# State-space operators prepared in another order, and weight casts at other counts, in a streaming encoder block on eight cores

**Trace summary.** How to read it: one execution, slowest core, us unless ns; L and a number is a source line. 1 busy time by engine, 2 the same in 40 slices (tenths; PEclk the granted TensorE clock), 3 DMA queues, 4 the chain that set the end, 5 groups by cost and what they waited for, 6 DMA issues and landing times.

```text
span 2593.5 us, 37489 instructions; the slowest of 8 cores (2574.9 to 2593.5 us)
## 1 busy us (share of the span) xinstructions
PE 2384.9 (92%) x12916; PEld 1090.1 (42%) x12916; DVE 1287.0 (50%) x2355; ACT 994.8 (38%) x1457; POOL 241.7 (9%) x206
## 2 busy tenths in 40 slices
PE   4677879779979999999999999999999999999997
PEld 1243434333434444444444444444444444444443
DVE  2663464452554535554374636554464635364334
ACT  4433333233333524254243524253243424253443
POOL 0000010000200301030000300030100200030130
PEclk8789989889989999999999999999999999999998
DMA  8969766797995476537654476536654566446452
GB/s 275 290 206 245 209 182 184 171 190 186 238 216 179 146 255 241 176 128 231 205 215 173 158 251 237 187 129 222 228 198 160 176 212 230 162 153 193 153 166 98
DMA packets 108071, 509.27 MB, mean 196 GB/s; under 512 B 12144, under 2 KB 12528, under 8 KB 72432
## 3 DMA queue, kind: packets, MB, share of 16 engines
q1 hardware_dynamic: 78336, 429.14, 50.0%
q0 software_dynamic: 8096, 24.77, 6.9%
q10 hardware_dynamic: 21456, 52.96, 6.1%
HBM read 473.41 MB, written 80.74 MB: 214 GB/s over the span
## 4 chain that ended last, share of the span: by engine, by line
PE 80%; DMA 12%; DVE 4%; issue 1%; ACT 1%; SPq 1%; DVEq 0%; POOL 0%; ACTq 0%; POOLq 0%
PE psum L452 41%; PE psum L465 21%; PE psum L427 8%; DMA sb_wslots<-wscratch 7%; PE psum L580 4%; DMA sb_hT<-wpack 4%; PE psum L596 2%; PE psum L416 1%; DMA sb_yT<-x 1%; DVE sb_R L1422 1%; DVE sb_R L1757 1%; ACT sb_wslots L1051 1%; DMA sb_pooled<-s5c 0%; DVE sb_sqF L1422 0%; DVE sb_hid L1422 0%
## 5 line engine op out<-in xcount | busy, mean ns | idle before, releaser
L452 PE MATMUL psum<-sb_hnF,sb_wslots 128*128 128x512 bf16 x5632 | 1289.0, 386 | 55.8 <-DMA sb_wslots<-wscratch 33.0
L452 PEld LDWEIGHTS psum<-sb_hnF,sb_wslots 128*128 128x128 bf16 x5632 | 552.5, 99 | 736.5 <-issue 104.7
L465 PE MATMUL psum<-sb_hid,sb_wslots 128*128 128x512 bf16 x2816 | 614.4, 380 | 3.4 <-DMA sb_wslots<-wscratch 3.3
L1422 DVE TENSOR_TENSOR sb_hid<-sb_silu_t,psum 128x512 bf16<-128x512 f32 x352 | 241.6, 686 | 695.7 <-PE psum L452 511.3
L465 PEld LDWEIGHTS psum<-sb_hid,sb_wslots 128*128 128x128 bf16 x2816 | 275.4, 98 | 337.1 <-issue 7.1
L957 ACT ACTIVATE sb_silu_t<-psum 128x512 f32<-128x512 f32 x352 | 210.1, 597 | 376.6 <-PE psum L452 367.7
L935 ACT ACTIVATE sb_sqF<-sb_hT 128x512 bf16<-128x512 f32 x200 | 122.7, 627 | 514.6 <-DVE sb_hT L1478 510.0
L1478 DVE SCALAR_TENSOR_TENSOR sb_hT<-psum,sb_hT 128x512 f32<-128x512 f32 x128 | 88.5, 691 | 428.4 <-PE psum L465 428.4
L427 PE MATMUL psum<-sb_hnM,sb_wslots 128*128 128x512 bf16 x744 | 170.0, 382 | 18.7 <-DMA sb_wslots<-wscratch 14.6
L2152 POOL TENSOR_TENSOR sb_R<-sb_R,sb_rstdE 128x512 f32<-128x512 f32 x56 | 82.0, 1465 | 1040.5 <-DVE sb_R L1667 1040.5
L1422 DVE TENSOR_TENSOR sb_sqF<-sb_sqF 128x512 bf16<-128x512 bf16 x234 | 111.6, 481 | 19.7 <-ACT sb_sqF L935 8.4
(11 more groups left out here) (137 smaller groups left out, 1673.3 us busy)
## 6 DMA issues: line engine op xcount, KB each, us to landing
sb_wslots<-wscratch SPq DMA_DIRECT2D x211, 1024.0 KB, 5.6
sb_wslots<-wscratch SPq DMA_DIRECT2D x120, 704.0 KB, 5.0
sb_yT<-x SPq DMA_DIRECT2D x96, 256.0 KB, 8.1
sb_hT<-wpack SPq DMA_DIRECT2D x17, 1024.0 KB, 14.4
out<-sb_hT ACTq DMA_DIRECT2D x64, 256.0 KB, 4.0
wscratch<-wpack POOLq DMA_DIRECT2D x15, 1024.0 KB, 21.9
sb_hT<-x ACTq DMA_DIRECT2D x56, 256.0 KB, 6.3
kept_h<-sb_hT SPq DMA_DIRECT2D x7, 2048.0 KB, 12.1
```

What stands on the lines that cost most here:

```text
L452: ins = pe.matmul(up_bank(m, second), lhsT=slot_of(blk)[:, o:o + 128], rhs=hnF[:, k, :], start=k == 0, stop=k == 7)
L465: ins = pe.matmul(dn_bank(dt_), lhsT=slot_of(blk)[:, k * 128:(k + 1) * 128], rhs=hid[:, k, :], start=k == 0, stop=k == NM - 1)
L1422: return dve.tensor_tensor(out=o, in0=a, in1=b, op=op)
```

**Timings so far.**

| | us |
|---|---|
| median of 3 runs | 2603.41 (2600.12 to 2606.54) |
| profiled execution, its own time | 2595.01 |
| its span on the slowest core (core 6) | 2593.5 |
| spans of the other cores | 2574.9 to 2592.3 |

**Computes.**

```python
h = x
h = h + 0.5 * swiglu(rmsnorm(h, g1), w1, w3, w2)          # first network, 1024 -> 2816 -> 1024
z = rmsnorm(h, gm) @ w_in
y_ssm  = s5_mixer(z[:, :512], ...)                        # 32 groups of 16 channels, 64 complex states each
y_pool = pool_mixer(z[:, 512:], ...)                      # causal means over 2, 4, 8, 16 positions
h = h + concat(rmsnorm(y_ssm), rmsnorm(y_pool)) @ w_out
h = h + 0.5 * swiglu(rmsnorm(h, g2), v1, v3, v2)          # second network
h = h + sigmoid(rmsnorm(h, gg) @ w_gate) * rmsnorm(p @ w_proj, gp)
return rmsnorm(h, gf)
```

**Change tried.** On PE the transposes go four maps to a bank: 8 banks `("PT", g4)` for 32 `("PT", g)`. They begin at piece 8 (12 before) and take four pieces; the sum for window 1 (`sum_x(1)`) goes among them; the products `R` begin at piece 17 (20 before), two a piece. ACT reads a bank of four maps with one copy, ahead of its cast at pieces 8 to 11. On DVE the small powers take two pieces for six; the doublings `L` = 1 to 8 take one piece, 16 goes behind the scaled maps, 32 behind the `R`; the scaled maps take one quarter a piece (two before), at pieces 12 to 15 (18 and 19 before); the norms of window 1 start at piece 22, one a piece. On POOL the casts get other counts: glu, wout0 and wout1 go from 44, 50, 56 to 60, 64, 70, f2_up0 goes behind `x_squares(2)`, and the rest is spread otherwise; f2_dn4 goes behind `x_squares(3)`.

```diff
@@ PE prologue
-                for _ in range(10):
-                    yield
-                sum_x(1)
-                yield
-                yield
+                for _ in range(8):
+                    yield
                 pe.wait_ge(pro_dve, 4)
-                for g in range(32):
...
-                    key = ("PT", g)
+                for g4 in range(8):
+                    key = ("PT", g4)
                     begin(key)
-                    pe.transpose(bank(key)[:, 0:64], Pr[hs, gp, :], ident[hs, hs])
-                    pe.transpose(bank(key)[:, 64:128], Pi[hs, gp, :], ident[hs, hs]).then_inc(m_full, 1)
-                    if g % 6 == 5 or g == 31:
+                    for g in range(4 * g4, 4 * g4 + 4):
...
+                        pe.transpose(bank(key)[:, o:o + 64], Pr[hs, gp, :], ident[hs, hs])
+                        ins = pe.transpose(bank(key)[:, o + 64:o + 128], Pi[hs, gp, :], ident[hs, hs])
+                    ins.then_inc(m_full, 1)
+                    if g4 == 5:
+                        sum_x(1)
+                    if g4 % 2 == 1:
                         yield
-                yield
-                yield
+                for _ in range(5):
+                    yield
                 pe.wait_ge(pro_dve, 5)
...
-                    if g4 in (0, 1, 3, 5):
+                    if g4 in (1, 3, 5):
                         yield
@@ ACT prologue
+                    if 8 <= s <= 11:
+                        for g4 in (2 * s - 16, 2 * s - 15):
+                            read_out(("PT", g4), PT[:, 4 * g4:4 * g4 + 4, :], bank(("PT", g4)).rearrange("p (g x) -> p g x", g=4))
...
-                    elif 12 <= s <= 17:
-                        for g in range(6 * s - 72, min(6 * s - 66, 32)):
-                            read_out(("PT", g), PT[:, g, :], bank(("PT", g))[:, 0:128])
@@ DVE prologue
-                for L in (1, 2, 4, 8, 16, 32):
+                def e_table(L):
...
-                    if L in (4, 16, 32):
-                        yield
-                dve.wait_ge(*full(("PT", 31)))
+                for L in (1, 2, 4, 8):
+                    e_table(L)
+                yield
+                dve.wait_ge(*full(("PT", 7)))
                 for g4 in range(4):
...
-                    if g4 % 2 == 1:
-                        yield
+                    yield
+                e_table(16)
+                yield
                 for g4 in range(8):
...
-                    if g4 in (0, 1, 3, 5, 7):
-                        if g4 > 1:
-                            x_norm(1, (g4 - 3) // 2)
+                    if g4 % 2 == 1:
                         yield
                 dve.wait_ge(rt_ready, 32)
+                e_table(32)
...
-                for k in (4, 5, 6, 7):
-                    yield
+                for k in range(8):
                     x_norm(1, k)
+                    yield
@@ POOL
-            casts_behind((44, "glu"), (50, "wout0"), (56, "wout1"), (62, "f2_up0"))
+            casts_behind((60, "glu"), (64, "wout0"), (70, "wout1"))
             x_squares(2)
-            casts_behind((78, "f2_up1"), (88, "f2_up2"), (98, "f2_up3"), *[(82 + 6 * j, "f2_up%d" % j) for j in range(4, 11)],
-                         (145, "proj"), (148, "f2_dn0"), (152, "f2_dn1"), (156, "f2_dn2"), (158, "f2_dn3"), (160, "f2_dn4"))
+            casts_behind(*[(74 + 5 * j, "f2_up%d" % j) for j in range(6)], *[(64 + 7 * j, "f2_up%d" % j) for j in range(6, 11)],
+                         (137, "proj"), (141, "f2_dn0"), (146, "f2_dn1"), (151, "f2_dn2"), (158, "f2_dn3"))
...
-                    casts_behind((174, "f2_dn5"), (176, "f2_dn6"), (178, "f2_dn7"), (182, "gate0"), (186, "gate1"))
+                    casts_behind((170, "f2_dn4"), (174, "f2_dn5"), (178, "f2_dn6"), (182, "f2_dn7"), (186, "gate0"), (190, "gate1"))
```

More of the change, by code:

```diff
@@ L149, in build_program @@
     number_x(1)
-    number(*[("PT", g) for g in range(32)])
+    number(*[("PT", g4) for g4 in range(8)])
     number(*[("R", g4) for g4 in range(8)])
@@ L615, in chunk_state @@
                         pe.wait_ge(rt_ready, 32)
-                        for g in (29, 30, 31):
-                            pe.wait_ge(*freed(("PT", g)))
+                        for g4 in (5, 6, 7):
+                            pe.wait_ge(*freed(("PT", g4)))
                     for gb in range(2):
@@ L658, in prologue @@
             def prologue():
-                for _ in range(10):
+                for _ in range(8):
                     yield
-                sum_x(1)
-                yield
-                yield
                 pe.wait_ge(pro_dve, 4)
-                for g in range(32):
-                    gp = g % 16
-                    hs = slice((g // 16) * 64, (g // 16) * 64 + 64)
-                    key = ("PT", g)
+                for g4 in range(8):
+                    key = ("PT", g4)
                     begin(key)
-                    pe.transpose(bank(key)[:, 0:64], Pr[hs, gp, :], ident[hs, hs])
-                    pe.transpose(bank(key)[:, 64:128], Pi[hs, gp, :], ident[hs, hs]).then_inc(m_full, 1)
-                    if g % 6 == 5 or g == 31:
+                    for g in range(4 * g4, 4 * g4 + 4):
+                        gp = g % 16
+                        hs = slice((g // 16) * 64, (g // 16) * 64 + 64)
+                        o = (g % 4) * 128
+                        pe.transpose(bank(key)[:, o:o + 64], Pr[hs, gp, :], ident[hs, hs])
[4 more added lines that the diff above has]
+                    if g4 % 2 == 1:
                         yield
-                yield
-                yield
+                for _ in range(5):
+                    yield
                 pe.wait_ge(pro_dve, 5)
@@ L1622, in prologue @@
                                                  op0=ALU.mult, op1=ALU.add).then_inc(rt_ready, 1)
[L1623 to L1625 removed]
+                    if g4 % 2 == 1:
                         yield
                 dve.wait_ge(rt_ready, 32)
+                e_table(32)
                 dve.memset(vp4[:, :, :, 0:2].rearrange("p a s c -> p (a s) c"), 0.0).then_inc(halo, 1)
[L1629 removed]
                 yield
[L1632 removed]
+                for k in range(8):
+                    x_norm(1, k)
                     yield
[L1634 removed]
             def gelu_cubic(w, qq):
```

4 lines of the change are left out of this document (removed).

**Forecast.** PE sets the pace from pass five on; the start is limited by DMA in stretches, by something else in the holes. 20 + 9 + 8 + 4 = 41 us against 2603.4 forecast 2562 us, range 2538 to 2588.

**Effect.** Faster: a run takes 1.5% less time than it did.

The changed kernel takes 0.9851 of the time before, 95% interval 0.9808 to 0.9893: 2564.6 us on the scale of the 2603.4 us median, 38.8 us less. Measured again later, it took 0.9888 (0.9864 to 0.9912), 29 us less. The two intervals overlap: the gain is some 30 to 40 us by the middle values, and between 23 and 50 us by the ends of the intervals. All ratios here compare fast executions with fast ones. Its profiled execution took 2562.67 us, with a span of 2561.1 us on core 4 and 2560.3 us on core 6. All rows of after here are those of core 6, since the rows of before are too.

The account below looks back on a forecast made before the run.

Parts of the forecast that it names:

- Term A: Pass one, operators: fewer, larger read-outs and DVE work spread over steps end it at 215 us; 20 us, bounds 8 and 26.
- The second estimate, by the engines' time: Pass one: DMA work carried without any hole would end it at 118 + 53 + 40 = 211 us.
- Rival 1: Pass one: staging is the bound, not DVE; 16 us in all, 2587 us; chance 0.15.
- Term B: Wait of 18.3 us in step 2 of pass two: later wout0 and wout1 casts save 9 us, bounds 3 and 18.
- the hole of term A: Idle DMA in pass one, 115 to 190 us, share 0.71: 22 us, while DVE's clumps hold up casts and staging.
- Cost nothing; without that cover 25 us: Pass two: casts moved there, 3.5 MB or 25 us of engines, fit its idle DMA time.
- rival 3: Pass two: piled-up casts starve its loads, slower at 2619 us; sign: weight waits over 5 us in 300 to 440; chance 0.05.
- the cover: Pass two, 335 to 365 us: 14 us more casts go into 16 us of idle engines, DVE the bound there.
- Terms C and D: Passes three and four: moved casts shorten PE's waits; 8 us (bounds 0 and 18) and 4 us (bounds -5 and 10).
- The stated signs: Window marks: pass one near 215 us, DMA share over 0.85, step 2 wait about 9 us, passes from five on unchanged.

Follow-up runs that it names:

- e5: Changed kernel with the DVE work in clumps again: doublings 16 and 32 at pieces 12 and 13, two quarters of the scaled maps a piece; ratio 0.9935.
- e1: Kernel before with the new operator part alone, all casts at their old counts; ratio 0.9963.
- e10: Kernel before with the new operators and glu, wout0, wout1 at 60, 64, 70, f2_up0 at 72, all later counts as before; ratio 0.9868.
- e2: Kernel before with the new cast counts alone, operators as they were; ratio 0.9926.
- e12: Changed kernel with later cast counts in passes two (f2_up2 to f2_up5) and four (f2_dn4 to gate1), pass three as in the changed kernel; ratio 0.9821.
- e8: Changed kernel with later cast counts in passes two, three and four; ratio 0.9794.
- e9: The changed kernel itself, measured again; ratio to the kernel before 0.9888.

**Why the prediction was right in the total and wrong in its parts.**

The total (2562 us, measured 2564.6 and, again, 2574) came out where it was put because terms were missed in both directions. That is luck, and not the sum.

**Term A, the path of pass one (20 us).** The end was forecast at 215 us, and is 212.4 us on core 6. Of the forecast's steps, the pace of DVE and PE holds: `hid` is 4.93 us apart where I had 5.0, and 7.0 to 7.33 us where I had 7.4. Two steps do not hold. The start was taken as fixed: "ahead of it the staging sets the pace in both kernels". It was not fixed; PE took up tile 12 after a wait of 14.03 us for a map bank, and `hid` of that tile now comes at 113.88 us, 10.6 us earlier than before (124.53). I had noted that ACT "now reads ahead of its cast, so PE no longer waits behind a cast for a bank", and costed it at nothing, because the group of waits that I showed leaves out the line with that wait. And the eight down tiles, forecast at 38 us, take 47.6 us (164.75 to 212.37), with 6.7 us of waits for staged blocks and one tile of 7.19 us: the staging is the bound there. Minus 10 and plus 10. The second estimate, by the engines' time, added work counted from 115 us to a start at 118; from 115 us it gives 208, not 211, and so stood 7 us under the path and not 4. e5 puts the spacing at 11 to 13 us, and banks, earlier place and the rest at 9, and e1 shows that with the three casts where they were the operators give 14 us at the end of pass one, 20 us behind step 2 and 10 us in the total. So by itself the term is 20 us where it was looked for, and near its lower bound of 8 in the total. Rival 1 described a true limit, but as one that comes with the counts of before, which the change moves.

**Term B, the casts at the end of pass one (9 us).** Mis-sized, in the direction of its upper bound. e10 against e1 is nearly the term by itself (f2_up0 is ten counts later too): 7 us at the end of pass one, 14 us behind step 2, 17.6 us at the end of pass two, and 25 us by the ratios (0.9963 and 0.9868, with the spread of two measurements). The upper bound was all 18.3 us of the wait, and the wait is 2.18 us now. I had argued that the wait lay partly in the hole of term A, and so took 9 of the 14. Behind step 2 the casts alone gain 14 us (e2) and 14 us beside the new operators (e10 against e1), so the term overlaps with A in nothing that the marks show. Together A and B give 34 us in e10 (0.9868) for the 29 forecast; at step 2 it is 41 us on core 6 and 35 in the median.

**"Cost nothing; without that cover 25 us"** is the step that failed. The casts go into pass two, where I set 14 us more of them against 16 us of idle engines in 335 to 365 us. Pass two takes 212 us where I had 193 to 198, and the sign named for rival 3, a wait for weights of over 5 us in 300 to 440 us, is there with 18.5 us. Rival 3's mechanism came, at about its price of 25 us (16 us of lead left of 41), without its premise that A and B be eaten, so its total of 2619 us did not. Three things were wrong in the cover. The pile was counted too small: between `x_squares(2)` and the first down tile POOL issued two casts before (at 335.5 and 365.4 us) and issues five now (two at 295.4, then at 303.6, 328.4 and 339.4), 3 MB more and not 2, or 22 us of the engines at 7.2 us a MB, against 16 us of idle. The 16 us of idle were read from 30 us, and not from what stands behind them: the reloads of `x` by SP and ACT (twelve of 256 KB) follow in the kernel before too (ACT's from 359 us on, now from 317); it is not PE's lead that brings them there, as e2, with 14 us of lead in place of 35, has the same wait. And the casts were counted as MB into idle time, and not as a share of the engines beside a load with a due time.

The rule in the Trainium skill, "DMA: Bandwidth & Descriptors", section on queues, rings and completion order, that an engine goes round the queue rows that have work a packet at a time, agrees with the trace in packets: 352, 364 and 370 of the three queues in 345 to 360 us. In the prediction it was used to size term B (an estimate of 14 us by it), and that was nearer than my 9 to what was measured, 14 us behind step 2 and 17.6 at the end of pass two. Used on pass two it would have asked for what a packet of each queue takes, which is below.

**Terms C and D (8 and 4 us).** As local sizes they hold or are exceeded: pass three is 184 us for the 190 forecast, pass four 170 for 171, and against e10 the new counts save 10 us in pass three and 5 behind it. But e10, which has the old counts there, ends at the same total. So what C and D gave, pass two had taken before, and the 12 us forecast for the counts of passes two to four are not there: with 0.9868 in e10 against 0.9888 and 0.9851 of the changed kernel, they are worth between -5 and 4 us.

**The stated signs.** Right: the end of pass one, the DMA share of 115 to 190 us (0.86, forecast over 0.85), the wait ahead of the first `R` (0.65 us, under 3), passes three, four and later. Wrong: the wait in step 2 (2.18 us, forecast 9), pass two, and PE's waits for `hid`, forecast under 5 us and now 21.3 us in all. That last one was a misreading: of the 17.2 us of the earlier trace rows, 16.7 stood ahead of 90 us, where the first `hid` tiles wait for staging, and only 0.6 in the stretch of the clumps, where PE's idle time stands under `R` and the map banks. Of the 21.3 us now, 14.2 stand ahead of 90 us and 7.2 behind, at the quarters.

Open: what makes the difference between 0.9851 and 0.9888, for which the last section has a candidate; whether e12 or e8 is the best; and why in e1 the slowest core ended pass one 15 us behind the median.

**What to carry to other kernels.**

A hole in a DMA-bound start is idle time only for work that has no loads with a due time beside or right behind it: before moving copies into it, list for each stretch of steps which copies will be issued there before and after the change, and which loads and reloads stand beside them. Price such a pile by the share of the engines that it takes from the queue that is waited for, not by its MB against idle time. And a line of waits that is left out of a list because its engine is thought to wait for something else anyway is the one to look up.

**What the runs showed of the hardware.**

Three queues that all had work got about equal numbers of packets but by no means equal time. In 345 to 360 us of the changed kernel (240 us of engine time), POOL's 352 packets took 60.2%, which is 0.41 us each; ACT's 364 and SP's 370 took 19.0 and 18.9%, 0.12 us each. POOL's are packets of casts from float32 to bfloat16, 3.9 KB each by the MB of the row, the others plain loads of 1.8 and 2.0 KB. A cast packet is twice as large and holds an engine 3.3 times as long, and so a single queue of casts beside two queues of loads takes not a third of the engines but three fifths.

The second is a lower clock that two cores hold while their neighbours do not. On cores 2 and 3 of e5 the granted clock stayed at 0.71 to 0.81 from 145 to 215 us although PE was busy without a gap, 5.8 us a down tile for 4.91, while the six others were at 1.00 from 165 to 180 us. What PE had done before does not part them: in 115 to 145 us it was busy for 20.5 and 22.4 us on the two, and for 20.0 to 22.3 us on the six. Nor do the clumps. In the second profiled execution of the changed kernel (e9) cores 4 and 5 had 0.81 from 145 to 215 us as well, again with PE busy nearly all the time, and core 5 took 46.39 us for its eight down tiles; the six others had 1.00 in 145 to 165 us. Core 5 there:

```profile
180.00:200.00 20.00, 20.00 (x78) 8.26 (x76) 6.19 (x11) 7.35 (x7) 0.00 (x0) 0.81 0.97 281
```

In both executions all eight cores are at 1.00 in 1000 to 1500 us. In the first measurement of the changed kernel no core of the two executions behind the ratio has a mean clock under 0.970; in the second, four of five have two or four cores at 0.961 to 0.966, and the fifth is the fastest of them, 2567.9 us. That is a candidate for the difference between 0.9851 and 0.9888. What puts a pair of cores there is not shown.
